# Loading the modulation weights by rows instead of column blocks, and four input buffers with an own load stage in the norm phase

**Profiler page.** The page is one execution under the profiler, slowest core; times in us unless marked ns, Lnnn a source line. Parts: engine busy times, 40 slices in busy tenths (PEclk is TensorE's granted clock), DMA queues, the critical chain, the costliest instruction groups (busy, mean ns, idle before and its releaser), DMA issues.

```text
span 2383.8 us, 29798 instructions; the slowest of 8 cores (2368.7 to 2383.8 us)
## 1 busy us (share of the span) xinstructions
PE 1402.3 (59%) x9012; PEld 778.3 (33%) x9012; DVE 919.5 (39%) x2370; ACT 856.0 (36%) x1668; POOL 442.8 (19%) x484
## 2 busy tenths in 40 slices
PE   3513467777777878664254336423643394698669
PEld 0102224454454444322132123213322243343224
DVE  1114333424433432334434353435345445362343
ACT  1124315555555557445025402531352107231100
POOL 1110132313313311101301130112013001131220
PEclk7555569899999998776567657655775595798879
DMA  6643001010010020000100100020000155101223
GB/s 213 212 98 93 27 1 18 1 19 1 1 19 1 2 28 2 1 1 5 18 1 0 14 9 1 1 22 1 1 1 1 53 160 74 25 1 14 23 71 141
DMA packets 87237, 81.86 MB, mean 34 GB/s; under 512 B 64612, under 2 KB 68900, under 8 KB 86820
## 3 DMA queue, kind: packets, MB, share of 16 engines
q0 software_dynamic: 60512, 29.36, 8.5%
q1 hardware_dynamic: 26568, 50.59, 6.7%
HBM read 88.33 MB, written 8.39 MB: 41 GB/s over the span
## 4 chain that ended last, share of the span: by engine, by line
PE 37%; DVE 17%; DMA 15%; ACT 12%; issue 11%; POOL 7%; DVEq 1%; ACTq 0%; POOLq 0%; SPq 0%
PE psum L638 5%; PE psum L1016 5%; DMA arena<-ada_w 4%; PE psum L629 4%; DMA arena<-odd_w_in 4%; PE psum L1098 3%; DVE arena L911 3%; PE psum L790 3%; DMA arena<-x 3%; DMA arena<-even_w_in 2%; POOL arena L864 2%; DVE arena L848 2%; PE psum L1163 2%; PE psum L1172 2%; PE psum L471 2%
## 5 line engine op out<-in xcount | busy, mean ns | idle before, releaser
L636 ACT ACTIVATE arena<-psum 128x512 bf16<-128x512 f32 x576 | 299.0, 603 | 182.4 <-PE psum L629 180.0
L638 PE MATMUL psum<-arena 128*128 128x129 bf16 x2304 | 238.2, 229 | 38.2 <-ACT arena L636 35.9
L629 PE MATMUL psum<-arena 128*128 128x512 bf16 x576 | 229.5, 408 | 0.7 <-DVE arena L556 0.7
L638 PEld LDWEIGHTS psum<-arena 128*128 128x128 bf16 x2304 | 168.3, 103 | 157.3 <-issue 137.1
L874 PE MATMUL psum<-arena 128*64 128x128 bf16 x288 | 36.8, 304 | 222.9 <-DVE arena L866 172.6
L864 POOL TENSOR_TENSOR arena<-arena 128x512 f32<-128x512 f32 (+1 forms) x40 | 46.2, 1155 | 599.6 <-ACT arena L862 593.1
L348 PE MATMUL psum<-arena 128*128 128x128 f32 x272 | 65.4, 422 | 143.6 <-DVE arena L346 137.6
L1016 PE MATMUL psum<-arena 128*128 128x512 bf16 x512 | 120.6, 395 | 37.4 <-DVE arena L1006 37.4
L911 DVE SCALAR_TENSOR_TENSOR arena<-arena,psum 128x128 f32<-128x128 f32 x280 | 91.3, 346 | 88.5 <-POOL arena L892 61.6
L954 ACT COPY arena<-psum 64x512 f32<-64x512 f32 x32 | 18.5, 578 | 291.7 <-PE psum L952 291.7
L900 PE MATMUL psum<-arena 64*128 64x128 bf16 x288 | 40.1, 299 | 116.7 <-DVE arena L911 116.7
(11 more groups left out here) (187 smaller groups left out, 2766.1 us busy)
## 6 DMA issues: line engine op xcount, KB each, us to landing
arena<-x SPq DMA_DIRECT2D x32, 512.0 KB, 4.2
arena<-ada_w POOLq DMA_DIRECT2D x12, 1024.0 KB, 6.0
arena<-ada_w SPq DMA_DIRECT2D x12, 1024.0 KB, 12.5
arena<-even_w_in POOLq DMA_DIRECT2D x36, 256.0 KB, 4.4
out<-arena SPq DMA_DIRECT2D x16, 512.0 KB, 2.6
arena<-even_w_out SPq DMA_DIRECT2D x8, 512.0 KB, 5.8
arena<-odd_w_in POOLq DMA_DIRECT2D x16, 256.0 KB, 4.5
arena<-odd_w_out SPq DMA_DIRECT2D x8, 512.0 KB, 5.1
```

The costliest lines, as they stand in the source:

```text
L629: S.op("pe", lambda: pe.matmul(bank(sb), lhsT=kTm[:, j * 128:(j + 1) * 128], rhs=qT[hp][:, i * 512:(i + 1) * 512], start=True, stop=True), ...
L636: S.op("act", lambda: act.activation(out=Et[es], in_=bank(sb), func=AF.Exp), reads=[PB[sb]], writes=[d_E[es]])
L638: S.op("pe", lambda t=t: pe.matmul(acc(m, t)[:, 0:129], lhsT=Et[es][:, t * 128:(t + 1) * 128], rhs=vaug[hp][:, j, 0:129], start=False, sto ...
```

**Starting point.**

| what | value |
|---|---|
| time, median of 3 | 2391.31 us |
| profiled execution, its own time | 2385.44 us |
| its span, slowest core | 2383.8 us |
| TensorE / VectorE / ScalarE / GpSimd busy | 59% / 39% / 36% / 19% |
| HBM read, written | 88.33 MB, 8.39 MB |

**Task.**

```python
def adaln(cond, w, b):                      # w: 1024 x 3072 per layer, fp32
    m = jnp.matmul(jax.nn.silu(cond), w) + b
    return jnp.split(m, 3, axis=-1)         # shift, scale, gate
def modulate(t, gain, shift, scale):
    return rms_norm(t, gain) * (1 + scale) + shift
# each layer:
#   h = modulate(x or ctx, norm_g, shift, scale); p = matmul(h, w_in)
#   ... attention || HGRN2 (layer 0), gMLP || short conv (layer 1) ...
#   x = x + gate * matmul(y, w_out)
```

**Modification.** The weights are loaded in blocks of 128 rows, all 3072 columns: 8 blocks per layer instead of 6, each in two halves of 768 KB, in contiguous pieces of 6 KB per partition (2 KB before). Every block is multiplied into six PSUM banks, which accumulate over the eight blocks, so all six bias additions of a layer come after its last block. In the norm phase the load of a tile becomes a stage of its own, one step ahead of the square, and the inputs have four buffers. The phase's working memory starts lower, at NW - 6900. In layer 1 the load stage is empty.

```diff
-    wada = [AR.f32(8, 512) for _ in range(3)]
-    wadab = [AR.bf16(8, 512), AR.bf16(8, 512)]
+    wada = [AR.f32(3 * D) for _ in range(3)]
+    wadab = [AR.bf16(3 * D), AR.bf16(3 * D)]
...
-        for n in range(6):
+        for k in range(8):
...
-                    out=wada[slot][:, hh * 4:(hh + 1) * 4, :], in_=adaw_d[l].rearrange("(k p) n -> p k n", p=128)[:, hh * 4:(hh + 1) * 4, n * 512:(n + 1) * 512]),
+                    out=wada[slot][:, hh * 1536:(hh + 1) * 1536], in_=adaw_d[l][k * 128:(k + 1) * 128, hh * 1536:(hh + 1) * 1536]),
...
-            S.op("dve", ... out=wadab[bs_][:, 0:3, :] ...)
-            S.op("act", ... out=wadab[bs_][:, 3:4, :] ...)
-            S.op("act", ... out=wadab[bs_][:, 4:6, :] ...)
-            S.op("pool", ... out=wadab[bs_][:, 6:8, :] ...)
-            for k in range(8):
-                S.op("pe", ... bank(pbk)[0:2, :], lhsT=csT[:, k, :], rhs=wadab[bs_][:, k, :], start=(k == 0), stop=(k == 7) ... inc=(k == 7))
-            S.op("dve", lambda n=n, pbk=pbk: dve.tensor_tensor(out=Rrow[...], in0=bank(pbk)[0:2, :], in1=adab[...], op=ALU.add), ...)
+            S.op("dve", ... out=wadab[bs_][:, 0:1024] ...)
+            S.op("act", ... out=wadab[bs_][:, 1024:1536] ...)
+            S.op("act", ... out=wadab[bs_][:, 1536:2560] ...)
+            S.op("pool", ... out=wadab[bs_][:, 2560:3072] ...)
+            for n in range(6):
+                S.op("pe", ... bank(n)[0:2, :], lhsT=csT[:, k, :], rhs=wadab[bs_][:, n * 512:(n + 1) * 512], start=(k == 0), stop=(k == 7) ...)
+        for n in range(6):
+            S.op("dve", lambda n=n: dve.tensor_tensor(out=Rrow[...], in0=bank(n)[0:2, :], in1=adab[...], op=ALU.add), ...)
-        pt = bank(1)[:, 0:32].rearrange("p (j r) -> p j r", r=2)
+        pt = bank(6)[:, 0:32].rearrange("p (j r) -> p j r", r=2)
...
     def norm_phase(l, ntiles, src_fn, top):
-        xt = [AR.f32(D), AR.f32(D)]
+        nxt = 4 if l == 0 else 0
+        xt = [AR.f32(D) for _ in range(nxt)]
...
-                xin, xdep = xt[s], d_xt[s]
+                xin, xdep = xt[i % 4], d_xt[i % 4]
...
+            def s0():
+                if sdep is None:
+                    S.dma("sp", lambda: sp.dma_start(out=xt[i % 4], in_=src), writes=[d_xt[i % 4]], semdep=d_xt[i % 4])
             def s1():
-                if sdep is None:
-                    S.dma("sp", lambda: sp.dma_start(out=xt[s], in_=src), writes=[d_xt[s]], semdep=d_xt[s])
...
-            return [s1, s2, s3]
+            return [s0, s1, s2, s3]
...
-    norm_phase(0, 18, src0, NW - 4800)
+    norm_phase(0, 18, src0, NW - 6900)
```

More of the change, by code:

```diff
@@ L278, in build @@
         S.dma("sp", lambda l=l: sp.dma_start(out=adab[0:2, :], in_=adab_d[l].partition_broadcast(2)), writes=[d_adab], semdep=d_adab)
-        for n in range(6):
+        for k in range(8):
             slot = wi % 3
             bs_ = wi % 2
-            pbk = (0, 4)[wi % 2]
             wi += 1
@@ L286, in build @@
                 qe_ = sp if hh == 0 else pool
-                S.dma(qn_, lambda l=l, n=n, slot=slot, hh=hh, qe_=qe_: qe_.dma_start(
-                    out=wada[slot][:, hh * 4:(hh + 1) * 4, :], in_=adaw_d[l].rearrange("(k p) n -> p k n", p=128)[:, hh * 4:(hh + 1) * 4, n * 512:(n + 1) * 512]),
+                S.dma(qn_, lambda l=l, k=k, slot=slot, hh=hh, qe_=qe_: qe_.dma_start(
+                    out=wada[slot][:, hh * 1536:(hh + 1) * 1536], in_=adaw_d[l][k * 128:(k + 1) * 128, hh * 1536:(hh + 1) * 1536]),
@@ L289, in build @@
                     writes=[d_wada[slot][hh]], semdep=d_wada[slot][hh])
-            S.op("dve", lambda slot=slot, bs_=bs_: dve.tensor_copy(out=wadab[bs_][:, 0:3, :], in_=wada[slot][:, 0:3, :]), reads=[d_wada[slot][0]], writes=[d_wadab[bs_][0]])
-            S.op("act", lambda slot=slot, bs_=bs_: act.copy(out=wadab[bs_][:, 3:4, :], in_=wada[slot][:, 3:4, :]), reads=[d_wada[slot][0]], writes=[d_wadab[bs_][1]])
-            S.op("act", lambda slot=slot, bs_=bs_: act.copy(out=wadab[bs_][:, 4:6, :], in_=wada[slot][:, 4:6, :]), reads=[d_wada[slot][1]], writes=[d_wadab[bs_][2]])
@@ L293, in build @@
-            S.op("pool", lambda slot=slot, bs_=bs_: pool.tensor_copy(out=wadab[bs_][:, 6:8, :], in_=wada[slot][:, 6:8, :]), reads=[d_wada[slot][1]], writes=[d_wadab[bs_][3]])
-            for k in range(8):
-                part = 0 if k < 3 else (1 if k == 3 else (2 if k < 6 else 3))
-                S.op("pe", lambda k=k, bs_=bs_, pbk=pbk: pe.matmul(bank(pbk)[0:2, :], lhsT=csT[:, k, :], rhs=wadab[bs_][:, k, :], start=(k == 0), stop=(k == 7)),
-                     reads=[d_cv, d_wadab[bs_][part]], writes=[PB[pbk]], inc=(k == 7))
@@ L298, in build @@
-            S.op("dve", lambda n=n, pbk=pbk: dve.tensor_tensor(out=Rrow[0:2, n * 512:(n + 1) * 512], in0=bank(pbk)[0:2, :], in1=adab[0:2, n * 512:(n + 1) * 512], op=ALU.add),
-                 reads=[PB[pbk], d_adab], writes=[d_R])
-        pt = bank(1)[:, 0:32].rearrange("p (j r) -> p j r", r=2)
+            S.op("dve", lambda slot=slot, bs_=bs_: dve.tensor_copy(out=wadab[bs_][:, 0:1024], in_=wada[slot][:, 0:1024]), reads=[d_wada[slot][0]], writes=[d_wadab[bs_][0]])
+            S.op("act", lambda slot=slot, bs_=bs_: act.copy(out=wadab[bs_][:, 1024:1536], in_=wada[slot][:, 1024:1536]), reads=[d_wada[slot][0]], writes=[d_wadab[bs_][1]])
@@ new lines, in build @@
+            S.op("act", lambda slot=slot, bs_=bs_: act.copy(out=wadab[bs_][:, 1536:2560], in_=wada[slot][:, 1536:2560]), reads=[d_wada[slot][1]], writes=[d_wadab[bs_][2]])
+            S.op("pool", lambda slot=slot, bs_=bs_: pool.tensor_copy(out=wadab[bs_][:, 2560:3072], in_=wada[slot][:, 2560:3072]), reads=[d_wada[slot][1]], writes=[d_wadab[bs_][3]])
+            for n in range(6):
+                part = (0, 0, 1, 2, 2, 3)[n]
+                S.op("pe", lambda k=k, n=n, bs_=bs_: pe.matmul(bank(n)[0:2, :], lhsT=csT[:, k, :], rhs=wadab[bs_][:, n * 512:(n + 1) * 512], start=(k == 0), stop=(k == 7)),
+                     reads=[d_cv, d_wadab[bs_][part]], writes=[PB[n]])
@@ L301, in build @@
+        for n in range(6):
+            S.op("dve", lambda n=n: dve.tensor_tensor(out=Rrow[0:2, n * 512:(n + 1) * 512], in0=bank(n)[0:2, :], in1=adab[0:2, n * 512:(n + 1) * 512], op=ALU.add),
+                 reads=[PB[n], d_adab], writes=[d_R])
+        pt = bank(6)[:, 0:32].rearrange("p (j r) -> p j r", r=2)
         for j in range(16):
             S.op("pe", lambda j=j: pe.transpose(out=pt[:, j, :], in_=Rrow[0:2, j * 128:(j + 1) * 128], identity=identF[0:2, 0:2]),
-                 reads=[d_R, d_const], writes=[PB[1]], inc=(j == 15))
@@ L304, in build @@
-        S.op("dve", lambda l=l: dve.tensor_copy(out=modsc[:, l, 0, :, :], in_=pt[:, 0:8, :]), reads=[PB[1]], writes=[d_mods])
-        S.op("dve", lambda l=l: dve.tensor_copy(out=modsc[:, l, 2, :, :], in_=pt[:, 8:16, :]), reads=[PB[1]], writes=[d_mods])
+                 reads=[d_R, d_const], writes=[PB[6]], inc=(j == 15))
+        S.op("dve", lambda l=l: dve.tensor_copy(out=modsc[:, l, 0, :, :], in_=pt[:, 0:8, :]), reads=[PB[6]], writes=[d_mods])
+        S.op("dve", lambda l=l: dve.tensor_copy(out=modsc[:, l, 2, :, :], in_=pt[:, 8:16, :]), reads=[PB[6]], writes=[d_mods])
@@ L322, in norm_phase @@
         stat = AR.f32(3, 18)
-        d_xt = [Dep("xt0"), Dep("xt1")]
+        d_xt = [Dep("xt%d" % i_) for i_ in range(nxt)]
         d_xn = [Dep("xn0"), Dep("xn1")]
```

**Predicted.** The norm phase was taken as bound by a loop through two input buffers, 6.4 us a turn. Savings of 45 us there and net 4 us in the weight stage sum to 49: 2391 - 49 = 2342 us, range 2330 to 2356.

**After the run.** Faster: a run takes 1.7% less time than it did.

| what | before | after |
|---|---|---|
| time, median of 10 | 2392.95 us | 2349.79 us |
| ratio, 95% interval | | 0.9828 [0.9811, 0.9846] |
| profiled execution, its own time | 2385.44 us | 2349.86 us |
| its span, slowest core | 2383.8 us | 2348.3 us |
| first constant load starts (end of the weight stage), mean of 8 cores | 121.3 us | 127.9 us |

The kernel is 1.7% faster, about 41 us by the ratio. The norm phase gave 43.9 us and the weight stage took some back.

A forecast was written before the change was run, and what follows sets the result against it.

The forecast's parts named there:

- the main term: Norm phase: four input buffers take the loads off the path, 104.9 us becomes 60, saving 45 us.
- the smaller term: Weight stage: 6 us less in loads, 2 us given back by additions at the end, net 4 us saved.
- The rival: Norm phase only reaches 4.5 us a tile, saving 33 us; weight stage costs 10 more; 2368 us, within 2% (chance 0.46).
- 6 us less in loads: Weight stage: row blocks were expected to take 6 us off the weight loads.
- 2 us more for the additions: End of weight stage: six additions of 0.69 us follow one another after the last block, giving back 2 us.
- a bandwidth limit while both queues load: Weight stage, where the SyncE queue runs ahead: 297 GB/s at a DMA share of 0.92 is the limit, bytes unchanged.
- 5.3 was forecast: Weight stage, only the GpSimd queue left: a turn of load and cast goes from 7 us to an estimated 5.3 us.

The follow-up runs named there:

- second profile: Only the norm part of the change, with the weight stage of the kernel before whole, against the kernel before: 2342.25 us, ratio 0.9805.

**Why the prediction was right.**

2342 us with a range of 2330 to 2356 us was forecast; 2349.79 us was measured, ratio 0.9828. The direction and the main term were right, the smaller term had the wrong sign: 41 us came of the 49 us that were summed, and the range was wide enough for that.

- **The main cause: the norm phase's loads left the path.** With two input buffers a load could start only when the scaling of the tile two earlier was done, and each turn was square, root, scale and then a load of about 4 us, 6.4 us together. One turn served one tile and not two because of the order of the steps, newest tile first: on VectorE the scaling of a tile stands behind the reciprocal of the next one (in the chain 0.06 us of reciprocal come right before 0.76 us of scaling), so its buffer comes free only after the next tile's square. The prediction did not say this, and no run has another order. With four buffers the chain of waits has no load in it and ScalarE never waits for x, where it waited 51.9 us before. The phase fell from 119.6 to 75.7 us, 43.9 us. The prediction had 45. With the norm part of the change alone, and the weight stage of before, the phase took 75.5 us and the kernel 2342.25 us, ratio 0.9805: this part makes the whole gain.
- **ScalarE sets the new pace.** 3.75 us a tile was worked out from its square and root (1.45 us) and four modulations of 0.55 us; 3.63 us was measured, and its busy share in the phase is 16.2 of 20 us. (The prediction read that ScalarE had worked for less than half of the time before; it was half, 10.0 of 20 us.) The rival, waits between engines that hold the phase at 4.5 us a tile, did not come: ScalarE waited 8.7 us for TensorE in the whole phase.
- **What earns is the buffers, not the own stage.** With the load back in the stage of the square the phase took 76.0 us; the SyncE queue holds only loads there and runs ahead as far as buffers are free. Three buffers gave 77.9 us: the old loop then spans two tiles, by estimate 6.4 / 2 = 3.2 us each, under ScalarE's pace, except early in the phase, where loads took 5.4 us.
- **The weight stage: this step was wrong.** 6 us less in loads and 2 us more for the additions were forecast, 4 us saved. The 6 us stood without a working: with the same bytes, a bandwidth limit while both queues load, and a GpSimd turn that costs the same per byte when it is alone, as the prediction itself read them, the loads come out equal. The stage ended 6.6 us later than in the kernel before, and 3.9 us later than in a second profile with the same column blocks; the 2.7 us between those two are what two profiles of one code differ by. What failed is the cost of GpSimd's quiet turns, of which there are more. On the cores shown, the five turns beside a busy SyncE queue took 60.0 us before and 52.0 us after; the quiet ones, 7 of 12 before and 11 of 16 after, took 48.6 and 61.6 us. They carry 8.25 MB instead of 7 MB, at 7.5 us per MB instead of 6.9: a quiet turn took 5.6 us where 5.3 was forecast, and 5.3 would have been the same per byte. Against the second profile the account is: four more turns cost 5.6 us of GpSimd's waits, shorter casts gave 2.7 us back, and the later additions cost 0.9 us, not 2.
- **The stage is bound by turns.** With GpSimd's load of the next block issued ahead of its cast, the weight stage with row blocks ended at 107.8 us instead of 127.9, and the kernel took 2331.4 us, ratio 0.9756. With column blocks and the same edit it ended at 104.7 us. A fourth weight buffer shortened the SyncE queue's wait for buffers from 23.2 to 15.6 us and not the stage; its wait at the bias load of layer 1, behind which that layer's weight loads stand, grew from 24.3 to 30.9 us. The Trainium skill, "DMA: Bandwidth & Descriptors", section "Anatomy of one DMA — SWDGE (gpsimd) path", gives a load on this path a fixed part of about 2.0 us. The traces agree that a part does not shrink with the block: the quickest load of this queue took 5.43 us for 1 MB and 4.42 us for 768 KB, so three quarters of the bytes took 0.81 of the time, and by estimate from these two 1.4 us stay (the pieces differ too, 2 KB and 6 KB). With the rate that the Trainium skill gives in that section, a load of 768 KB would be 3.8 us by estimate, and the quiet ones took 4.4 us and more. The Trainium skill, same title, section "Rules for kernel authors", advises to issue a DMA early and wait late so that the fixed part overlaps. The 20 us of the earlier issue agree with the advice; how much of them is the fixed part no run shows.
- **The rest.** 43.9 us less a loss of 3.9 to 6.6 us is 37 to 40 us; the first projection started 37.7 us earlier in the mean of the cores (269.9 to 232.2 us), and the ratio says 41 us with an interval of some 4 us on either side.

Open: the 3.1 us between row and column blocks with the earlier issue are hardly more than the 2.7 us by which two profiles of the same code differ, though the chains show 5.9 us more of additions at the layers' ends with row blocks. Open too: why the kernel with the load back in the square's stage took 4 to 6 us more in all in its fastest executions, in another group of runs, though its norm phase was equal. Not tried: a second buffer for the bias row, so that the SyncE queue need not wait for layer 0's last addition.

**What to carry to other kernels.**

Find the turn of the loop through the buffers, and ask from the program order what releases one. Here square to scaling takes 2.3 us and a load 4 us, and a buffer is released only after the next tile's square, so the turn of 6.4 us serves one tile with two buffers and two tiles with three, 3.2 us each by estimate. Once that is below the busiest engine's own time a further buffer only covers loads that are slowed by others. A queue that both issues loads and casts what they bring has one load in flight, so cutting its blocks smaller adds turns; issue the next load ahead of the cast before changing the blocks' shape. Count the turns by the chain, long and quiet ones apart, and don't size them from the bandwidth of the busy stretch. A small load into a buffer that is still in use holds up every large one behind it in its queue.

**What the runs showed of the hardware.**

- On the GpSimd queue a load in a quiet turn took 4.4 to 5.7 us for 768 KB in pieces of 6 KB and 5.4 to 6.1 us for 1 MB in pieces of 2 KB. With the SyncE queue moving its half at the same time the same loads took up to 12.6 and 11.8 us.
- ScalarE at 38 instructions in 20 us of small dependent work shows 81% busy and is the bound all the same. Four of its modulations, 0.46 us each, take 2.11 us, so about 0.1 us passes between two of them; waits were 1.9 us of the 20.
